# A 31-tap depthwise convolution, three of its eight channel chunks moved from TensorE to VectorE

## The chip, the core and the metric

The kernel runs on one core of a Trainium2 chip. The metric is the device time of one execution in microseconds (us); less is better. The core has a matrix engine (TensorE, PE in the profile, with its weight loads as PEld), a vector engine (VectorE, DVE), an activation engine (ScalarE, ACT), GpSimd (POOL) and SyncE (SP), which here only starts DMA transfers. Each engine runs its own program in order; they meet through semaphores.

## The reference, cut to what matters

The program is a small network on 256 tokens of 1024 channels, all in float32: a recurrent and pooling mixer, two cross attentions, two feed-forward blocks, one conformer convolution, then a block of dilated and windowed attention and a mixture of 32 experts. The change touches the conformer convolution alone:

```python
def causal_dwconv(x, w, b):          # w: [31, 1024]
    y = lax.conv_general_dilated(x, w[:, None, :], window_strides=(1,),
        padding=[(30, 0)], feature_group_count=1024, ...)
    return y + b

def conformer_conv(x, norm, w1, b1, dw_w, dw_b, ln_g, ln_b, w2, b2):
    h = rms_norm(x, norm) @ w1 + b1
    h = jax.nn.glu(h, axis=-1)
    h = causal_dwconv(h, dw_w, dw_b)
    h = jax.nn.silu(layer_norm(h, ln_g, ln_b))
    return h @ w2 + b2
```

Every channel of `h` is a sum of 31 shifted copies of itself, each times one weight of that channel. The layer norm behind it takes the mean over all 1024 channels, so it needs every channel's sum.

## The kernel before, in words

Activations lie transposed: 8 chunks of 128 channels on the partitions, 256 tokens along the free dimension. Weights come from memory in one long stream of slabs of 128 x 1024 float32 (512 KB). The phases are named in `PHASES`; those around the change are `pw1` (16 slabs, the two halves of the GLU), `k1` (8 slabs, the keys of the second cross attention), `cw` (the convolution's weights), `v1` (8 slabs, its values), `pw2` (8 slabs). Much later come `win`, `brd`, `brs`, `wout` (62, 4, 8 and 8 slabs), and then `moe`, the experts, fetched in pieces of 2 MB or 1 MB into a ring of places.

To keep float32 precision, most slabs are split in two: ScalarE copies a slab from `raw` to `wh` (line 773), and VectorE (line 1335) or GpSimd (line 1218), in turn by the number of the split, writes `wl = raw - wh`. TensorE then does three products (lines 2202 to 2204, 2347 to 2349) or two (2209, 2211). `split` is issued three slabs ahead of use. The convolution's slabs are not split.

SyncE's program loads slab after slab in order (line 646). `raw` has 12 slots, and a load waits until what used its slot is done: for a split slab, until its `wl` is written. From slab `SHORT0` = 276 to `SHORT1` = 348 only six slots are used, since the attention keeps its scores in the other six; from 348 all twelve are used again, and the load of slab `SHORT1 + HALF` = 354 waits until the attention's last head is out (`attn2_hi`). These numbers are places in the whole stream, whatever phase falls on them. Before the change `wout` is slabs 350 to 357 and `moe` begins at 358. Behind the last slab SyncE starts the expert loads; of these, numbers 5, 6 and 7 go to slots 0 to 3, 4 to 7 and 8 to 11 of `raw` and each first waits for the split of the last slab in these slots. Loads 0 to 4 have other places, mostly filled earlier.

The convolution before: VectorE writes the GLU's result into `hpad`, 30 zeros and 256 tokens for each chunk (line 1741). SyncE copies it by DMA into `shifted0` (chunks 0 to 4) and `shifted1` (chunks 5 to 7), 16 transfers each, with four shifted copies on 32-partition groups (line 658); it does so between two slab loads. `conv()` on TensorE then does 64 small matmuls a chunk (line 2385), ScalarE adds the bias and writes `cv` (line 969), and `ln_mean` (line 2367) sums the channels with a matmul against ones: chunks 0 to 5 inside `conv()`, chunks 6 and 7 behind the first `v1` slab, in `ln_hook`. VectorE takes the splits of `v1` 0 and 2 after the last `k1` result, ScalarE those of `v1` 0 to 3 ahead of the first `conv_out`. Then VectorE subtracts the mean (line 1749), and squares, scale and SiLU follow between the `v1` slabs.

`V.fence()` makes VectorE wait for its own last instruction; `V.fence(1)` for the one before that.

Of the kernel before, what the change touches and what calls it, by code (L numbers as in the profile page):

```python
# [34 lines left out]
ALU = mybir.AluOpType  # L35
AX = mybir.AxisListType

P = 128
# [17 lines left out]
TURNS, STEPS = 4, 8  # L56
CW = KC
EARLY_C = 5
XH = 4
POOLS = (2, 4, 8, 16)  # L60
# [17 lines left out]
for _name, _k in PHASES:  # L78
# [6 lines left out]
        ("a_lambda", 8), ("b_group_b", 4), ("b_scale", 4), ("c_norm", 8), ("c_b_pw1", 16),  # L85
        ("c_dw_b", 8), ("c_ln_g", 8), ("c_ln_b", 8), ("c_b_pw2", 8),
        ("xa_norm0", 8), ("xa_norm1", 8), ("mem_norm0", 8), ("mem_norm1", 8), ("f_norm0", 8), ("f_norm1", 8),
# [235 lines left out]
def program(nc, stream, experts, cols_in, konst_in, masks_in, x_in, mem_in, router_in, out):  # L323
    ctx = ExitStack()
    with ctx:
# [40 lines left out]
        shifted0 = sb("shifted0", "yh", 0, [P, EARLY_C, TURNS, T + CONV_C - TURNS + 1])  # L366
        shifted1 = sb("shifted1", "ah", 0, [P, KC - EARLY_C, TURNS, T + CONV_C - TURNS + 1])
        cv = sb("cv", "arena", 34, [P, KC, T])
# [190 lines left out]
        def shifted(c):  # L559

            return shifted0[:, c, :, :] if c < EARLY_C else shifted1[:, c - EARLY_C, :, :]

# [69 lines left out]
        def _(sp):  # L632
# [19 lines left out]
            def shift_out(lo, hi, dst, landed):  # L652

                n = T + CONV_C - TURNS + 1
                sp.wait_ge(S("glu_out"), hi)
                for turn in range(TURNS):
                    for b in range(P // 32):
                        sp.dma_start(dst[32 * turn:32 * turn + 32, :, b, :],
                                     hpad[32 * b:32 * b + 32, lo:hi, turn:turn + n]).then_inc(landed, 16)
# [5 lines left out]
            for s in range((early + 6) * RAW, late * RAW):  # L665
                load(At(s))
                if s == S0["k1"] + RAW - 4:
                    sp.wait_ge(S("conv_padding"), 1)
                    shift_out(0, EARLY_C, shifted0, S("shifted0_in"))
                if s == S0["k1"] + RAW + 1:  # L670
                    wait_slab(sp, At(S0["pw1"] + 15))
                    shift_out(EARLY_C, KC, shifted1, S("shifted1_in"))
            with sp.Fori(0, SHORT0 // RAW - late) as i:
# [85 lines left out]
        def _(act):  # L759
            A = Program(act, S("scalar_chain"))  # L760

            def split(s):

                if s.base >= S0["moe"] or unsplit(s.base):
                    return
                wait_raw(act, s)
                if S0["v1"] <= s.base < S0["v1"] + SPLIT:
                    wait_slab(act, s + -(SPLIT + CW))
                elif S0["q0"] <= s.base < S0["q0"] + SPLIT:
                    wait_slab(act, s + -(SPLIT + 12))  # L770
                elif s.base >= S0["gk"] + SPLIT:
                    wait_slab(act, s + -SPLIT)
                A.done(act.activation(wh[:, s.base % SPLIT, :], raw[:, slot_of(s.base), :], ACT.Copy), w_hi)  # L773
# [191 lines left out]
            for n in range(4):  # L965
                split(At(S0["v1"] + n))
            for c in range(KC):
                wait_slab(act, At(S0["cw"] + c))
                A.done(act.activation(cv[:, c, :], conv_acc(c)[:, 0:T], ACT.Identity, bias=col("c_dw_b", c)),
                       S("conv_out"))  # L970
# [356 lines left out]
        def _(dve):  # L1327
# [393 lines left out]
            V.done(dve.memset(hpad[:, :, 0:CONV_C - 1], 0.0), S("conv_padding"))  # L1721

            for n in range(24):
                if n == 2:
# [7 lines left out]
                if 2 <= n < 18:  # L1732
                    for k in ([0, 1, 2] if n == 2 else [n] if n < 16 else []):
# [3 lines left out]
                        if k % 2:  # L1737
                            dve.wait_ge(S("glu_tanh"), c + 1)
                            V.done(dve.tensor_scalar(tb, tb, 0.5, 0.5, ALU.mult, ALU.add))
                            V.fence()  # L1740
                            V.done(dve.scalar_tensor_tensor(hpad[:, c, CONV_C - 1:T + CONV_C - 1], ta, col("c_b_pw1", c), tb,
                                                            ALU.add, ALU.mult), S("glu_out"))
                if n >= 16:
                    col_out("k1", n - 16, k_t[:, n - 16, :])
            split(At(S0["v1"]))
            split(At(S0["v1"] + 2))
# [451 lines left out]
        def _(pe):  # L2198
# [165 lines left out]
            def ln_mean(c):  # L2364

                pe.wait_ge(S("conv_out"), c + 1)
                last = pe.matmul(acc[0][:, 0:T], ones[:], cv[:, c, :], start=(c == 0), stop=(c == KC - 1))
# [3 lines left out]
            def conv():  # L2371

                pe.wait_ge(acc_out, KC * ACCS["pw2"])
                pe.wait_ge(rstd_b_ready, NORMS["c"] + 1)
                for c in range(KC):
                    s = At(S0["cw"] + c)
                    if c in (0, EARLY_C):
                        pe.wait_ge(S("shifted1_in" if c else "shifted0_in"), 16 * TURNS * P // 32)
                    if c >= 3:
# [12 lines left out]
            def ln_hook(kk):  # L2392

                if kk == 0:
                    ln_mean(KC - 2)
                    ln_mean(KC - 1)
                if kk == 2:
# [659 lines left out]
def _layout(i):  # L3057
# [22 lines left out]
    def ffn(l):  # L3080
# [15 lines left out]
    rows = np.broadcast_to  # L3096
    cols = {"ab_norm": _channels(a["ab_norm"][0]), "a_conv_w": _taps(a["a_conv_w"][0]),
            "a_conv_b": _channels(a["a_conv_b"][0]), "a_gate_x_b": _channels(a["a_gate_x_b"][0]),
# [56 lines left out]
```

## Time and profile before

| | |
|---|---|
| median of 3 runs | 1645.63 us (1643.53 to 1646.65) |
| the profiled execution's own time | 1644.31 us |
| its span | 1642.5 us |
| PE busy | 1487.2 us, 91% |
| PEld busy | 1183.5 us, 72% |
| DVE busy | 792.5 us, 48% |
| ACT busy | 581.3 us, 35% |
| POOL busy | 462.9 us, 28% |
| mean granted TensorE clock | 0.965 of full speed |

The page cuts the span into 40 slices of 41 us; each digit is a busy share in tenths. In the timeline a row has the start in us, the duration in us (of the whole row, from its first start to its last end, where xN says that it merges N instructions), engine, line, operation, output and inputs with their shapes, and in brackets the idle time before it and what ended it. In the chain of waits a row is start, length, engine and line. In a table of windows the columns are: window, its length, then busy us (and count) of PE, PEld, DVE, ACT and POOL, the granted TensorE clock (1.00 is 2.4 GHz, 0.50 is 1.2 GHz), the DMA engines' busy share, and GB/s moved.

### The profile page before, as it was taken

The numbers are of one execution on the slowest core, as the hardware profiler recorded it, in microseconds if no ns is written. First come the engines' busy times: TensorE is split into PE (matmuls) and PEld (weight loads), VectorE is DVE, ScalarE is ACT, GpSimd is POOL, SyncE is SP. The second block draws the span as 40 slices with busy tenths as digits, with TensorE's granted clock in tenths as the row PEclk, the third lists the DMA queues.
The fourth block names the chain that finished last, engine by engine and source line by source line (L and its number), as shares of the span: only waits on it lengthen the run. The fifth ranks groups of instructions, "written<-read, shape, count | busy, mean of one in ns | idle before, by whom it ended". The sixth has DMA issues, their size and how long they took to land.

```text
span 1642.5 us, 26987 instructions
## 1 busy us (share of the span) xinstructions
PE 1487.2 (91%) x10586; PEld 1183.5 (72%) x10586; DVE 792.5 (48%) x1537; ACT 581.3 (35%) x977; POOL 462.9 (28%) x257
## 2 busy tenths in 40 slices
PE   7999999999999999999999999999997667666687
PEld 6898988999999688889999888888962212222155
DVE  2675357777775165477776863768730000000001
ACT  2372355444453365444445333556411000000001
POOL 0322334555543142355554544222200000000000
PEclk9999999999999999999999999999999788878899
DMA  7454634555559553455552576244699999999997
GB/s 302 146 216 161 217 110 146 185 187 181 190 173 243 192 174 116 141 168 189 182 190 91 179 268 199 97 167 168 254 404 424 424 424 423 428 423 425 424 424 314
DMA packets 78836, 401.14 MB, mean 244 GB/s; under 512 B 8336, under 2 KB 12816, under 8 KB 67088
## 3 DMA queue, kind: packets, MB, share of 16 engines
q1 hardware_dynamic: 77584, 395.54, 64.8%
q10 hardware_dynamic: 1152, 4.20, 0.7%
q8 instruction: 71, 1.16, 0.3%
q14 instruction: 29, 0.24, 0.0%
HBM read 394.01 MB, written 1.05 MB: 241 GB/s over the span
## 4 chain that ended last, share of the span: by engine, by line
PE 65%; issue 28%; DVE 5%; ACT 1%; POOL 1%; DMA 0%; DVEq 0%; SPq 0%; POOLq 0%; ACTq 0%
PE pw L2209 13%; PE pw L2211 7%; PE acc L2202 5%; PE acc L2203 5%; PE acc L2204 5%; PE pw L2525 4%; PE pw L2202 3%; PE pw L2204 3%; PE pw L2203 3%; PE acc L2216 3%; PE acc L2385 2%; PE pw L2298 1%; PE pw L2347 1%; PE pw L2349 1%; PE pw L2348 1%
## 5 line engine op out<-in xcount | busy, mean ns | idle before, releaser
L1218 POOL TENSOR_TENSOR wl<-raw,wh 128x1024 fp32r<-128x1024 f32 x157 | 385.0, 2453 | 586.0 <-ACT wh L773 582.8
L773 ACT ACTIVATE wh<-raw 128x1024 fp32r<-128x1024 f32 x314 | 329.7, 1054 | 270.4 <-PE pw L2211 87.8
L2209 PE MATMUL pw<-a_pair,wh 128*128 128x512 f32 x952 | 337.9, 398 | 6.1 <-DVE cf L1671 3.3
L2211 PE MATMUL pw<-a_pair,wl 128*128 128x256 f32 x952 | 266.6, 280 | 0.0
L1335 DVE TENSOR_TENSOR wl<-raw,wh 128x1024 fp32r<-128x1024 f32 x157 | 203.3, 1295 | 100.4 <-ACT wh L773 100.2
L2209 PEld LDWEIGHTS pw<-a_pair,wh 128*128 128x128 f32 x952 | 178.9, 188 | 48.6 <-DVE cf L1671 7.1
L2202 PE MATMUL acc<-yh,wh 128*128 128x256 f32 x672 | 192.1, 286 | 0.5 <-DVE wl L1335 0.5
L2203 PE MATMUL acc<-yh,wl 128*128 128x256 f32 x672 | 190.1, 283 | 0.0
L2204 PE MATMUL acc<-yl,wh 128*128 128x256 f32 x672 | 190.0, 283 | 0.0
L2211 PEld LDWEIGHTS pw<-a_pair,wl 128*128 128x128 f32 x952 | 179.7, 189 | 0.0
L1229 POOL TENSOR_TENSOR small<-small 128x2 f32<-128x2 f32 x12 | 12.1, 1007 | 509.8 <-DVE small L2186 442.1
L2202 PEld LDWEIGHTS acc<-yh,wh 128*128 128x128 f32 x672 | 128.1, 191 | 4.7 <-issue 2.4
L2203 PEld LDWEIGHTS acc<-yh,wl 128*128 128x128 f32 x672 | 128.2, 191 | 0.1
L2204 PEld LDWEIGHTS acc<-yl,wh 128*128 128x128 f32 x672 | 128.2, 191 | 0.0
L2202 PE MATMUL pw<-a_pair,wh 128*128 128x256 f32 x320 | 93.3, 291 | 1.5 <-DVE gt L1843 1.5
L2203 PE MATMUL pw<-a_pair,wl 128*128 128x256 f32 x320 | 90.5, 283 | 0.0
L2204 PE MATMUL pw<-a_pair,wh 128*128 128x256 f32 x320 | 90.4, 283 | 0.0
L2525 PE MATMUL pw<-x_gained,raw 128*128 128x256 f32 x320 | 74.3, 394 | 8.3 <-DMA raw<-in_stream 8.3
L2525 PEld LDWEIGHTS pw<-x_gained,raw 128*128 128x128 f32 x320 | 62.8, 198 | 18.1 <-issue 8.7
L2131 DVE COPY slot_gate<-pw 32x1 f32<-32x1 f32 x32 | 5.0, 155 | 139.4 <-ACT slots_to_tokens L1148 138.7
L2097 DVE TENSOR_TENSOR expert_out_lo<-pw,expert_out_hi 128x512 fp32r<-128x512 f32 x14 | 9.0, 686 | 124.1 <-ACT expert_out_hi L1115 124.1
L1287 POOL TENSOR_TENSOR yl<-hid,yh 128x256 fp32r<-128x256 f32 x48 | 44.9, 935 | 76.8 <-ACT yh L930 76.8
(378 smaller groups left out, 2616.5 us busy)
## 6 DMA issues: line engine op xcount, KB each, us to landing
raw<-in_stream SPq DMA_DIRECT2D x358, 512.0 KB, 3.5
raw<-in_experts SPq DMA_DIRECT2D x27, 2048.0 KB, 40.1
ring_w<-in_experts SPq DMA_DIRECT2D x18, 2048.0 KB, 33.3
ring_y<-in_experts SPq DMA_DIRECT2D x28, 1024.0 KB, 36.5
early_e<-in_experts SPq DMA_DIRECT2D x10, 2048.0 KB, 35.8
ring_a<-in_experts SPq DMA_DIRECT2D x10, 2048.0 KB, 36.3
ring_k<-in_experts SPq DMA_DIRECT2D x9, 2048.0 KB, 37.0
ring_b<-in_experts SPq DMA_DIRECT2D x10, 1024.0 KB, 34.5
```

The source lines that it names most:

```text
L773: A.done(act.activation(wh[:, s.base % SPLIT, :], raw[:, slot_of(s.base), :], ACT.Copy), w_hi)
L1218: G.done(pool.tensor_tensor(wl[:, s.base % SPLIT, :], raw[:, slot_of(s.base), :], wh[:, s.base % SPLIT, :].bitcast(F32), ALU.subtract), w_ ...
L1287: G.done(pool.tensor_tensor(yl[:, j % 4, :], hid[:, j % 2, :], yh[:, j % 4, :].bitcast(F32), ALU.subtract), S("ffn_hid_lo"))
L1335: V.done(dve.tensor_tensor(wl[:, s.base % SPLIT, :], raw[:, slot_of(s.base), :], wh[:, s.base % SPLIT, :].bitcast(F32), ALU.subtract), w_lo_v)
L2202: pe.matmul(dst, wh[:, s.base % SPLIT, w], hi, start=start, stop=False, **kw)
L2203: pe.matmul(dst, wl[:, s.base % SPLIT, w], hi, start=False, stop=False, **kw)
L2204: return pe.matmul(dst, wh[:, s.base % SPLIT, w], lo, start=False, stop=stop, **kw)
L2209: pe.matmul(bank[:, 0:2 * T], wh[:, s.base % SPLIT, w], pair, start=start, stop=False, skip_group_check=True)
L2211: return pe.matmul(bank[:, 0:T], wl[:, s.base % SPLIT, w], pair[:, 0, :], start=False, stop=stop, skip_group_check=True)
L2216: return pe.matmul(dst, raw[:, slot_of(s.base), n * P:n * P + P], src, start=start, stop=stop, **kw)
L2385: ins = pe.matmul(conv_acc(c)[32 * b:32 * b + 32, 0:T], raw[:, slot_of(s.base), w:w + 32], shifted(c)[:, b, TURNS * j:TURNS * j + T], star ...
L2525: last = pe.matmul(pw[u % 4][:, 0:T], raw[:, slot_of(n), k * P:k * P + P], ax[:, k, :], start=(k == 0), stop=(k == KC - 1))
```

## The change

Chunks 5, 6 and 7 of the convolution are summed by VectorE straight from `hpad`, 31 instructions a chunk; TensorE keeps chunks 0 to 4. The stream has three slabs fewer, so that all phases from `v1` on move down by three in it (`wout` becomes 347 to 354, `moe` begins at 355), while `SHORT0` and `SHORT1` come out as before. 93 columns of weights are added to `cols`. `glu_out` is renamed `conv_vector` and counts the three finished sums as well.

```diff
-CW = KC
+CW = 5
 EARLY_C = 5
+CONV_V = (5, 6, 7)
...
-        ("c_dw_b", 8), ("c_ln_g", 8), ...
+        ("c_dw_b", 8), ("c_dw_w", (KC - CW) * CONV_C), ("c_ln_g", 8), ...
...
             def shift_out(lo, hi, dst, landed):
-                sp.wait_ge(S("glu_out"), hi)
+                sp.wait_ge(S("conv_vector"), hi)
...
                 if s == S0["k1"] + RAW - 4:
                     sp.wait_ge(S("conv_padding"), 1)
                     shift_out(0, EARLY_C, shifted0, S("shifted0_in"))
-                if s == S0["k1"] + RAW + 1:
-                    wait_slab(sp, At(S0["pw1"] + 15))
-                    shift_out(EARLY_C, KC, shifted1, S("shifted1_in"))
...
                 if S0["v1"] <= s.base < S0["v1"] + SPLIT:
-                    wait_slab(act, s + -(SPLIT + CW))
+                    wait_slab(act, At(max(n for n in range(S0["cw"]) if n % SPLIT == s.base % SPLIT)))
...
-            for c in range(KC):
+            for c in range(CW):
                 wait_slab(act, At(S0["cw"] + c))
...
+            def tap_sum(c, k):
+                w = col("c_dw_w", (c - CW) * CONV_C + k)
+                if k == 0:
+                    return dve.tensor_scalar(cv[:, c, :], hpad[:, c, 0:T], w, col("c_dw_b", c), ALU.mult, ALU.add)
+                return dve.scalar_tensor_tensor(cv[:, c, :], hpad[:, c, k:k + T], w, cv[:, c, :], ALU.mult, ALU.add)
+
+            def tap_sums(lo, hi):
+                for k in range(lo, hi):
+                    for c in CONV_V:
+                        V.fence(1 if k else 0)
+                        V.done(tap_sum(c, k), S("conv_vector") if k == CONV_C - 1 else None)
...
                 if n >= 16:
                     col_out("k1", n - 16, k_t[:, n - 16, :])
+                if n >= 18:
+                    tap_sums(2 * n - 36, 2 * n - 34)
+            tap_sums(12, CONV_C)
             split(At(S0["v1"]))
             split(At(S0["v1"] + 2))
...
             def ln_mean(c):
-                pe.wait_ge(S("conv_out"), c + 1)
+                if c < CW:
+                    pe.wait_ge(S("conv_out"), c + 1)
+                else:
+                    pe.wait_ge(S("conv_vector"), c - CONV_V[0] + KC + 1)
...
             def ln_hook(kk):
                 if kk == 0:
-                    ln_mean(KC - 2)
-                    ln_mean(KC - 1)
+                    for c in range(CW - 2, KC):
+                        ln_mean(c)
```

## Rows read from the trace of the kernel before

**Rows 1.** The page's 40 slices, PE and DMA.
```profile
PE   7999999999999999999999999999997667666687
...
DMA  7454634555559553455552576244699999999997
```

**Rows 2.** Windows: the convolution, and the experts' stretch.
```profile
540.00:560.00 20.00, 20.00 (x328) 10.97 (x324) 2.11 (x1) 3.66 (x7) 4.25 (x2) 1.00 0.40 134
...
1210.00:1600.00 390.00, 273.07 (x1884) 106.43 (x1880) 23.77 (x74) 29.28 (x52) 0.00 (x0) 0.86 1.01 424
```

**Rows 3.** The chain of waits, 533 to 569 us: start, length, line.
```profile
533.28 10.50 PE acc L2385 x192
543.77 0.63 PE acc L2367 x2
544.40 3.59 PE acc L2385 x64
...
565.50 0.23 PE pw L2347
...
568.27 0.86 PE acc L2367 x4
```

**Rows 4.** The timeline of VectorE in the `k1` phase.
```profile
518.92 0.42 DVE L1410 COPY k_t<-pw 128x256 f32<-128x256 f32 x1 [2.46 <-PE pw L2204]
520.07 1.23 DVE L1335 TENSOR_TENSOR wl<-raw,wh 128x1024 fp32r<-128x1024 f32 x1 [0.73 <-ACT wh L773]
521.80 0.43 DVE L1410 COPY k_t<-pw 128x256 f32<-128x256 f32 x1 [0.50 <-PE pw L2204]
```

**Rows 5.** The timeline of VectorE: instructions and bursts like the new ones.
```profile
214.65 0.35 DVE L1584 TENSOR_SCALAR prob<-prob,small 128x256 f32<-128x256 f32 x1
...
587.55 1.42 DVE L1763 TENSOR_TENSOR yl<-cv,yh 128x256 fp32r<-128x256 f32 x4
...
616.82 3.25 DVE L1376 SCALAR_TENSOR_TENSOR a_pair<-x_res,cols,a_pair 128x256 fp32r<-128x256 f32 x8
```

**Rows 6.** The timeline of VectorE, an instruction beside one of GpSimd.
```profile
102.34 2.47 DVE L1525 SCALAR_TENSOR_TENSOR z<-diag,z 128x256 f32<-128x256 f32 x1
```

**Rows 7.** The timeline of GpSimd: the same moment, and around the convolution.
```profile
102.09 2.45 POOL L1218 TENSOR_TENSOR wl<-raw,wh 128x1024 fp32r<-128x1024 f32 x1 [4.08 <-ACT wh L773]
...
523.00 2.40 POOL L1218 TENSOR_TENSOR wl<-raw,wh 128x1024 fp32r<-128x1024 f32 x1 [3.36 <-ACT wh L773]
538.62 5.72 POOL L1218 TENSOR_TENSOR wl<-raw,wh 128x1024 fp32r<-128x1024 f32 x2 [13.23 <-ACT wh L773]
```

**Rows 8.** The timeline of ScalarE: its first split of a `v1` slab.
```profile
536.23 1.06 ACT L773 ACTIVATE wh<-raw 128x1024 fp32r<-128x1024 f32 x1 [13.31 <-DMA raw<-in_stream]
```

**Rows 9.** Windows of 1 us in the experts' stretch: PE idle, then its clock.
```profile
1254.00:1255.00 1.00, 0.00 (x0) 0.00 (x0) 0.00 (x0) 0.00 (x0) 0.00 (x0) 1.00 1.04 442
...
1261.00:1262.00 1.00, 1.00 (x12) 0.16 (x4) 0.00 (x0) 0.00 (x0) 0.00 (x0) 0.79 0.96 410
...
1265.00:1266.00 1.00, 0.84 (x4) 0.20 (x8) 0.00 (x0) 0.00 (x0) 0.00 (x0) 0.50 1.04 442
...
1268.00:1269.00 1.00, 1.00 (x8) 0.40 (x4) 0.00 (x0) 0.00 (x0) 0.00 (x0) 0.80 1.08 459
```

**Rows 10.** The timeline of SyncE: expert loads 3b (line 695), 6 and 7 (line 688).
```profile
1164.55 0.43 SPq L695 DMA_DIRECT2D ring_k<-in_experts  x1
...
1180.01 3.90 SPq L688 DMA_DIRECT2D raw<-in_experts  x2
```

**Rows 11.** The timeline of VectorE: its splits of `wout` 4 and 6.
```profile
1174.01 1.23 DVE L1335 TENSOR_TENSOR wl<-raw,wh 128x1024 fp32r<-128x1024 f32 x1
...
1180.12 3.42 DVE L1335 TENSOR_TENSOR wl<-raw,wh 128x1024 fp32r<-128x1024 f32 x1
```

**Rows 12.** Windows: two thin places in the expert transfers.
```profile
1179.00:1183.00 4.00, 4.00 (x36) 4.00 (x35) 4.00 (x2) 0.64 (x1) 3.46 (x2) 1.00 0.62 184
...
1206.00:1210.00 4.00, 4.00 (x44) 1.18 (x38) 0.00 (x0) 0.00 (x0) 0.00 (x0) 1.00 0.67 201
```

More of the change, by code:

```diff
@@ L85 @@
         ("a_lambda", 8), ("b_group_b", 4), ("b_scale", 4), ("c_norm", 8), ("c_b_pw1", 16),
-        ("c_dw_b", 8), ("c_ln_g", 8), ("c_ln_b", 8), ("c_b_pw2", 8),
+        ("c_dw_b", 8), ("c_dw_w", (KC - CW) * CONV_C), ("c_ln_g", 8), ("c_ln_b", 8), ("c_b_pw2", 8),
         ("xa_norm0", 8), ("xa_norm1", 8), ("mem_norm0", 8), ("mem_norm1", 8), ("f_norm0", 8), ("f_norm1", 8),
@@ L366, in program @@
         shifted0 = sb("shifted0", "yh", 0, [P, EARLY_C, TURNS, T + CONV_C - TURNS + 1])
-        shifted1 = sb("shifted1", "ah", 0, [P, KC - EARLY_C, TURNS, T + CONV_C - TURNS + 1])
         cv = sb("cv", "arena", 34, [P, KC, T])
@@ L559, in shifted @@
         def shifted(c):
-            return shifted0[:, c, :, :] if c < EARLY_C else shifted1[:, c - EARLY_C, :, :]
+            return shifted0[:, c, :, :]
         def conv_acc(c):
@@ L1741, in _ @@
                             V.done(dve.scalar_tensor_tensor(hpad[:, c, CONV_C - 1:T + CONV_C - 1], ta, col("c_b_pw1", c), tb,
-                                                            ALU.add, ALU.mult), S("glu_out"))
+                                                            ALU.add, ALU.mult), S("conv_vector"))
                 if n >= 16:
                     col_out("k1", n - 16, k_t[:, n - 16, :])
+                if n >= 18:
+                    tap_sums(2 * n - 36, 2 * n - 34)
+            tap_sums(12, CONV_C)
             split(At(S0["v1"]))
@@ L2374, in conv @@
                 pe.wait_ge(rstd_b_ready, NORMS["c"] + 1)
-                for c in range(KC):
+                for c in range(CW):
                     s = At(S0["cw"] + c)
-                    if c in (0, EARLY_C):
-                        pe.wait_ge(S("shifted1_in" if c else "shifted0_in"), 16 * TURNS * P // 32)
+                    if c == 0:
+                        pe.wait_ge(S("shifted0_in"), 16 * TURNS * P // 32)
                     if c >= 3:
@@ L3096, in _layout @@
     rows = np.broadcast_to
-    cols = {"ab_norm": _channels(a["ab_norm"][0]), "a_conv_w": _taps(a["a_conv_w"][0]),
+    cols = {"ab_norm": _channels(a["ab_norm"][0]), "a_conv_w": _taps(a["a_conv_w"][0]), "c_dw_w": _taps(a["c_dw_w"][0])[:, CW * CONV_C:],
             "a_conv_b": _channels(a["a_conv_b"][0]), "a_gate_x_b": _channels(a["a_gate_x_b"][0]),
```

## The prediction

> **What bounds the kernel now.** I read the page's slices first: PE stands at 9 tenths from slice 2 to slice 30, then falls to 6 and 7 while DMA stands at 9 [rows 1]. So there are two regimes, and the windows show them without rounding: 20.00 us of PE in 20 us at the convolution, and in the experts' stretch 273 of 390 us with DMA full at 424 GB/s [rows 2]. The chain of waits comes third: around the change it is TensorE alone, convolution, `ln_mean`, first `v1` slab [rows 3]. What shortens TensorE's work before about 1160 us should come out at the end, since the first expert transfers are started from there; what delays an expert transfer behind that point comes out too, as the DMA engines have no room to catch up.
>
> **The convolution on TensorE.** A chunk is 64 matmuls in 3.59 us (the first three 3.50 each), an `ln_mean` between chunks 0.63 [rows 3]. Chunks 0 to 4 and three `ln_mean` take 10.50 + 2 x 3.59 + 3 x 0.63 = 19.6 us, so TensorE is through at 533.28 + 19.6 = 552.8 instead of 565.50: 12.7 us freed. The other five `ln_mean` move behind the first `v1` slab, where two take 0.86 us [rows 3]: three more are 1.3 us, put ahead of everything that needs the mean.
>
> **What VectorE has to do first.** In the new program the splits of `v1` 0 and 2 stand behind all 93 tap instructions, and TensorE's first `v1` slab needs the first of them. So `v1` starts when VectorE has done its taps, whatever TensorE has gained. That date:
> - Price. No row has this exact line, but line 1376 has its form: two inputs in SBUF, a scalar from `cols`, 128x256, a satisfied wait before each. Eight take 3.25 us and one alone 0.48 (the median of the line), so the step is (3.25 - 0.48) / 7 = 0.396 us [rows 5]. `V.fence(1)` waits for the last but one, which ended before then (0.48 against 2 x 0.396), so I take 0.396. Lower bound: 0.336, the step of two-input instructions without a pointer scalar, (1.42 - 0.41) / 3, with 0.41 the median length of one of them [rows 5]. Upper bound 0.52: 0.48 and 0.04 if each waited for its forerunner. The three of k = 0 are fully fenced with two pointer scalars: 0.45 each, from 0.35 with one [rows 5].
> - GpSimd. An instruction of this form that met GpSimd's split took 2.47 us, and ended 0.27 after it [rows 6, 7]; alone it takes 0.42. So each GpSimd split costs the taps about 2 us. The Trainium skill (SBUF — State Buffer, Who interferes with whom) says that a VectorE instruction with two SBUF inputs and a GpSimd one that reads SBUF exclude each other whole, first come first served. By that the next point could also turn round, with GpSimd held off by a burst: a rival below.
> - The sum. `k1` 2 is out at 519.34 [rows 4]. GpSimd's split of `k1` 5 ends just then; first taps k = 0, 1: to 521.8. Split of `k1` 6 (1.22 us [rows 4]): to 523.0, copy of `k1` 3: 523.3. GpSimd's split of `k1` 7 holds until 525.4 [rows 7]; six taps, first ending at 525.7: 527.7. Copy and six taps (0.34 + 6 x 0.396 = 2.7): 530.4, and 533.1. Now GpSimd's split of `v1` 1 comes in, since ScalarE is no longer held by its slab: before, ScalarE waited for the transfer until 536.23 [rows 8], with SyncE's 16 `shifted1` transfers ahead of it; these are gone, and it now waits for `k1` 6 on TensorE, 530.4. That costs 1.9, in the round after the copy of `k1` 6: 537.7. The split of `v1` 3 falls into the last round: 542.3. 57 taps x 0.396 = 22.6: 564.9. Split of `v1` 0: 1.2. TensorE starts `v1` at 566.3 with 0.15 for the first round's longer k = 0, against 565.50: **+0.8 us**. The 12.7 us have become idle time of TensorE.
> - With the move of `ln_mean`, +1.3: the chain mean, squares, scale, SiLU, `pw2` behind it is unchanged and TensorE is fully busy beside it, so both wait for the same date.
>
> **The clock.** TensorE would idle from 552.8 to 566.3. In the experts' stretch two idle gaps of about 2 us each between short bursts (1253 to 1260) were followed by the granted clock falling to 0.50 at 1261.8; from its resumption at 1265.2 TensorE worked at 0.50 until 1268.8 [rows 9]. With 13.5 us idle I expect 1.2 GHz at the resumption, and full clock some 3.6 us later: half of that work is lost, **+1.8 us**. Bounds: 0 (the clock stays) to 3.5 (seven us at half, as in the whole of the low stretch there).
>
> **The places in the stream.** Three slabs fewer, but the six-slot stretch stays at 276 to 348. Now `wout` 0 to 6 fit before slab 354 and only `wout` 7 waits for the attention. Expert load 5 then waits for the split of `wout` 4 (slot 3) instead of `wout` 1: VectorE finishes it at 1175.2 [rows 11]; load 6 for the splits of `wout` 5 to 7 instead of 2 to 5: VectorE's of `wout` 6 ends at 1183.5 [rows 11], where load 6 was started at 1180.01 [rows 10]. Load 7 waits for nothing more and follows. Ahead of load 5 lie only 1 slab, half of load 3 and half of load 4 (2.5 MB, 6 us) and load 5 itself takes 5 us at 424 GB/s: from 1177 to 1182, done before load 6. So the stream behind starts 3.5 us later than before. Part comes back: the expert queue ran thin at 1206 to 1210, 201 instead of 424 GB/s, 2.1 us' worth [rows 12], as the next place was freed by TensorE at 1207; with a queue 3.5 us longer there is no such gap. **+1.4 us.** Bounds: +3.5, and -3.7 if the 1.5 MB of stream that no longer come behind the attention count in full.
>
> **Costed at nothing.** The five `conv_out` of ScalarE (TensorE idles beside them), 1.5 MB of stream and 1.7 MB of shifted copies (DMA share 0.40 there [rows 2]), SyncE's wait for `pw1` 15 (it only held loads), the 48 KB more of `cols` at the start (0.1 us at 424 GB/s; I add it).
>
> **Sum.** 0.8 + 1.3 + 1.8 + 1.4 + 0.1 = +5.4 us on the profiled execution's 1644.31, so 1649.7; the median of the runs lies 1.3 higher: **1651.0 us**.
>
> **Rivals.**
> - Shorter taps, not slower than before. The step is 0.336, the row without a pointer scalar [rows 5]: 90 x 0.06 = 5.4 us back, 1645.6. It decides from 0.337 down, and the change would be faster by over 0.2% below 0.30. Against it: 0.396 in the nearest form. The Trainium skill (VectorE: DVE Perf Modes, The TRN2 errata) gives 58 + 256 cycles at 0.96 GHz for a fixed cost of an SBUF instruction, an estimate of 0.327 us; by that the time would be about 1644.8.
> - Longer taps. Each starts when its forerunner has ended, 0.484: 90 x 0.088 = +7.9, 1659. Against it: in the burst of line 1376 they overlap. The same page (The DRAIN you can't avoid) has the next instruction wait until the pipe is empty, which is this case; the burst of eight speaks against it.
> - GpSimd is held off by bursts: the two `v1` splits cost VectorE nothing (-3.7) and come behind the taps, in time for `v1` 1 and 3: 1647.3. For it: instructions that overlap leave no gap. Against: a copy from PSUM stands between bursts of six.
> - The queue gains: load 5 is not late and 1.5 MB are saved, -3.7 - 1.4: 1645.9. Against: the wait is in SyncE's order, and the split of `wout` 4 stands behind the fifth sum on VectorE.
>
> **Chances.** My case 0.60 (1648.0 to 1654, a twentieth of it under the bound), longer taps 0.14, shorter taps 0.12 (0.07 of it faster), held off 0.08, the queue 0.06. The range 1646.5 to 1657 leaves out the longer taps at full price and half of the shorter. A difference under 0.2%, 3.3 us, can't be told from none. So slower 0.57 + 0.14 = 0.71, same 0.03 + 0.05 + 0.08 + 0.06 = 0.22, faster 0.07.
>
> **What would show it.** In the changed kernel's timeline of VectorE: 57 taps from about 542 to 565 in steps of 0.40; PE idle before the first line 2347 for some 13 us, with VectorE's line 1335 as releaser; that line's start near 566; a granted clock of 0.50 around it; `pw2` and all behind it shifted by about 4 us until 1160; SyncE's load 6 3.5 us later against the `wout` phase, a DMA gap before it and none at 1207. I am wrong if TensorE's first `v1` product comes before 563, or if the shift at 1160 and that at the end differ by more than 3 us.

## The result, and the profile after

The changed kernel takes 1651.22 us (median of 8 runs, 1649.33 to 1652.99), the kernel before 1645.74 beside it: a ratio of 1.0035 [1.0026, 1.0044], 5.5 us slower. Run once more in a later comparison it took 1650.64 against 1643.38, ratio 1.0040 [1.0026, 1.0054]. The profiled execution took 1652.99 us (span 1651.2), the longest of the eight, so its span, 8.7 us over that of before, overstates the difference. The later one's profiled execution has a span of 1648.8 and is the median of its runs.

The page after: PE is busy 1476.4 us (1487.2 before), DVE 834.0 (792.5). TensorE is busy for 10.8 us less and the program is longer. Against [rows 1], PE is lower in two slices: 6 instead of 9 in the 14th, where the clock stands at 8, and 6 instead of 7 in the 34th. DMA differs in five slices, most in the 13th and 14th (7 and 3 instead of 9 and 5).

```profile
PE   7999999999999699999999999999997666666687
...
PEclk9999999999999899999999999999999888888799
DMA  7464634555557353355552576244599999999997
```

The timeline of VectorE after, from the last `k1` results to the mean; it answers to [rows 4] and to the prices of [rows 5]:

```profile
519.17 0.42 DVE L1407 COPY k_t<-pw 128x256 f32<-128x256 f32 x1 [2.46 <-PE pw L2218]
519.63 1.32 DVE L1724 TENSOR_SCALAR cv<-hpad,cols 128x256 f32<-128x256 f32 x3
...
523.52 4.39 DVE L1725 SCALAR_TENSOR_TENSOR cv<-hpad,cols,cv 128x256 f32<-128x256 f32 x6
...
530.88 2.45 DVE L1725 SCALAR_TENSOR_TENSOR cv<-hpad,cols,cv 128x256 f32<-128x256 f32 x6
...
533.59 6.37 DVE L1725 SCALAR_TENSOR_TENSOR cv<-hpad,cols,cv 128x256 f32<-128x256 f32 x6
...
540.22 25.02 DVE L1725 SCALAR_TENSOR_TENSOR cv<-hpad,cols,cv 128x256 f32<-128x256 f32 x63
565.15 2.36 DVE L1332 TENSOR_TENSOR wl<-raw,wh 128x1024 fp32r<-128x1024 f32 x2
574.18 2.74 DVE L1763 SCALAR_TENSOR_TENSOR cv<-acc,cv 128x256 f32<-128x256 f32 x8 [6.67 <-PE acc L2384]
```

63 taps run without a break in 25.02 us: the step is (25.02 - 0.48) / 62 = 0.396 us. Six take 2.45 us alone, 4.39 with one of GpSimd's splits (its split of `k1` 7) and 6.37 with two, so a split costs the taps 1.94 to 1.96 us. The two that the 6.37 us hold are in GpSimd's timeline (compare the last line of [rows 7]); the second line is the first of them by itself, from a shorter window:

```profile
531.89 6.20 POOL L1215 TENSOR_TENSOR wl<-raw,wh 128x1024 fp32r<-128x1024 f32 x2 [6.24 <-ACT wh L770]
...
531.89 3.68 POOL L1215 TENSOR_TENSOR wl<-raw,wh 128x1024 fp32r<-128x1024 f32 x1 [6.24 <-ACT wh L770]
```

That split has a record of 3.68 us, where one alone has 2.40. It was ready at 531.89, in the middle of six taps, and those six still took their 2.45 us. It got through only when they were done and VectorE's copy from PSUM came, at 533.25: GpSimd was held off for 1.3 us. From there on VectorE waited for GpSimd.

TensorE in its timeline is then idle for 13.4 us, and VectorE's split releases it:

```profile
552.40 0.70 PE L2384 MATMUL acc<-cv,ones 128*128 128x256 f32 x2
566.52 0.77 PE L2361 MATMUL pw<-wh,m_pair 128*128 128x512 f32 x1 [13.43 <-DVE wl L1332]
```

Windows of the changed kernel, first around that idle time, then in the expert loads (compare [rows 12]). The clock is 0.51 in the last 8 us of the wait, 0.50 in the work up to 571, and 1.00 only from about 571.9, 5.3 us after the work began at 566.52 (0.57 over the microsecond from 571):

```profile
558.00:566.00 8.00, 0.00 (x0) 0.00 (x0) 8.00 (x20) 0.00 (x0) 0.00 (x0) 0.51 0.00 0
566.00:571.00 5.00, 4.48 (x11) 3.54 (x12) 1.51 (x2) 0.00 (x0) 0.00 (x0) 0.50 0.69 233
571.00:572.00 1.00, 1.00 (x4) 0.81 (x3) 0.00 (x0) 0.00 (x0) 0.00 (x0) 0.57 0.97 373
572.00:577.00 5.00, 5.00 (x24) 4.18 (x24) 2.82 (x9) 3.42 (x9) 0.00 (x0) 1.00 0.29 115
1175.00:1181.00 6.00, 6.00 (x53) 6.00 (x52) 5.93 (x9) 1.89 (x4) 2.02 (x1) 1.00 0.01 3
1181.00:1187.00 6.00, 6.00 (x53) 6.00 (x52) 5.68 (x6) 3.36 (x5) 4.77 (x2) 1.00 0.93 351
1187.00:1190.00 3.00, 3.00 (x28) 3.00 (x27) 2.03 (x6) 0.00 (x0) 0.20 (x1) 1.00 0.34 66
1190.00:1213.00 23.00, 22.99 (x183) 20.39 (x185) 14.33 (x57) 7.61 (x20) 0.73 (x1) 0.93 1.00 417
```

In the chain of waits the first `v1` slab takes from 566.52 to 571.98, where the five `ln_mean` begin (two took 0.86 in [rows 3]):

```profile
571.98 2.16 PE acc L2384 x10
```

SyncE's queue after: the three expert loads into `raw` (5, 6, 7), and the load into the first expert place that TensorE's expert work frees, `early_e`. It answers to [rows 10].

```profile
1180.06 9.12 SPq L685 DMA_DIRECT2D raw<-in_experts  x3
...
1213.08 0.33 SPq L685 DMA_DIRECT2D early_e<-in_experts  x1
```

Three dates make a ruler for all that follows: the first use of the mean, the attention's last output, and that first freed place. Of before, its timeline:

```profile
569.17 2.74 DVE L1749 SCALAR_TENSOR_TENSOR cv<-acc,cv 128x256 f32<-128x256 f32 x8 [27.06 <-PE acc L2367]
...
1161.28 0.38 ACT L1024 ACTIVATE yh<-pw 128x256 fp32r<-128x256 f32 x1 [1.01 <-PE pw L2689]
...
1206.98 0.33 SPq L688 DMA_DIRECT2D early_e<-in_experts  x1
```

After, the attention's last output:

```profile
1165.97 0.39 ACT L1021 ACTIVATE yh<-pw 128x256 fp32r<-128x256 f32 x1 [1.00 <-PE pw L2706]
```

The mean is used 5.0 us later (574.18), the attention is out 4.7 later, the first place comes free 6.1 later, and the end is 8.7 later.

### The profile page after: what moved, and what is told of

It is laid out like the page before. It is cut to its first block, busy times and chain, and to the rows that moved or that the text cites. A ratio compares the mean times of both kernels' runs of the same rounds, so it can differ in the third digit from the quotient of the medians.

```text
span 1651.2 us, 26673 instructions
## 1 busy us (share of the span) xinstructions
PE 1476.4 (89%) x10394; PEld 1180.2 (71%) x10394; DVE 834.0 (51%) x1630; ACT 581.4 (35%) x974; POOL 462.7 (28%) x257
## 4 chain that ended last, share of the span: by engine, by line
PE 62%; issue 28%; DVE 7%; ACT 1%; POOL 1%; DMA 0%; DVEq 0%; SPq 0%; POOLq 0%; ACTq 0%
PE pw L2223 13%; PE pw L2225 7%; PE acc L2216 5%; PE acc L2217 4%; PE acc L2218 4%; PE pw L2542 4%; PE pw L2216 3%; PE pw L2218 3%; PE pw L2217 3%; PE acc L2230 3%; DVE cv L1725 3%; PE pw L2361 1%; PE pw L2312 1%; PE pw L2362 1%; PE pw L2363 1%
## 5 line engine op out<-in xcount | busy, mean ns | idle before, releaser
L2826 PE MATMUL pw<-raw,gathered 128*32 128x512 f32 x304 | 44.7, 720 | 26.6 <-DMA raw<-in_experts 26.6
```

The costliest lines, as they stand in the source:

```text
L2826: ins = pe.matmul(pw[bank + h][rows, :], stationary(e), expert_slab(m, e)[:, 512 * h:512 * h + 512], start=first, stop=last, skip_group_ch ...
```

## The experiments

The same dates, read from each timeline (us), with one more ahead of them, and the end counted from the attention. "Over before" is the difference of the medians, each beside its own runs of before (1645.74 for the change; 1644.29 for e1 to e4; 1643.38 for the change again, e5, e6 and e7; 1644.06 for e8, e9 and e10). The last column gives the 95% interval of the ratio; the ratio itself says a little else than the medians do, 5.8 us for the change and 6.6 for the change again.

The first date, the copy of `k1` 2's result ahead of the first tap, is a gauge. All changed kernels with three chunks have the same work up to there, and it lies between 517.88 and 519.41 in their traces. So a single date of one trace can carry up to 1.5 us that is no edit's doing. The distance from this copy carries less: to the mean's use it is 54.6 to 55.0 us in the four traces that are alike up to there (the change twice, e1, e2), and 50.3 before.

| kernel | copy of `k1` 2 | mean used | attention out | first place free | span | attention to end | over before | ratio |
|---|---|---|---|---|---|---|---|---|
| before | 518.92 | 569.17 | 1161.28 | 1206.98 | 1642.5 | 481.2 | | |
| the change | 519.17 | 574.18 | 1165.97 | 1213.08 | 1651.2 | 485.2 | +5.5 | 1.0026 to 1.0044 |
| the change again | 518.58 | 573.50 | 1165.06 | 1212.17 | 1648.8 | 483.7 | +7.3 | 1.0026 to 1.0054 |
| e1, old places | 518.38 | 573.24 | 1166.59 | 1212.28 | 1648.0 | 481.4 | +4.1 | 1.0015 to 1.0036 |
| e2, loads in another order | 518.26 | 572.85 | 1164.39 | 1211.47 | 1647.7 | 483.3 | +6.4 | 1.0028 to 1.0055 |
| e3, clock kept | 517.88 | 570.41 | 1161.94 | 1207.63 | 1645.4 | 483.5 | +4.1 | 1.0016 to 1.0035 |
| e4, splits first | 519.15 | 569.72 | 1162.30 | 1209.38 | 1645.8 | 483.5 | +3.5 | 1.0015 to 1.0036 |
| e5, mean later | 519.41 | 573.24 | 1162.52 | 1208.21 | 1646.4 | 483.9 | +4.4 | 1.0013 to 1.0031 |
| e7, before with 3 slabs fewer | 518.97 | 569.22 | 1161.04 | 1206.75 | 1644.8 | 483.8 | +3.0 | 1.0007 to 1.0025 |
| e10, e5 and old places | 518.12 | 571.66 | 1160.68 | 1206.39 | 1642.1 | 481.4 | +0.1 | 0.9992 to 1.0010 |
| e6, two chunks | 519.08 | 561.75 | 1153.58 | 1199.29 | 1636.7 | 483.1 | -5.8 | 0.9947 to 0.9974 |
| e9, e6 and old places | 518.11 | 561.21 | 1154.23 | 1199.93 | 1635.4 | 481.2 | -8.4 | 0.9938 to 0.9965 |
| e8, e6 and e2 | 518.30 | 560.98 | 1152.61 | 1198.31 | 1633.4 | 480.8 | -8.2 | 0.9941 to 0.9968 |

From this copy to the attention it takes 642.4 us before, 646.8 and 646.5 in the two traces of the change: 4.1 to 4.4 us more. The change again was expected at 5.0 to 6.0 us over before and came at 7.3; its trace has 483.7 us behind the attention, near the 483 thought possible, though the late first place was there again.

### e1: the old places in the stream

The theory: the cost is 4 us before the attention (a late start, a slow clock, five `ln_mean`) and 1 to 3 behind it, since the stream has three slabs fewer. Here the eight slabs stay and the last three are passed over.

```diff
+CS = KC            # slabs of the convolution in the stream
...
+                wait_emptied(pe, USE0["v1"] - 4)
+                for c in range(CW, CS):
+                    s = At(S0["cw"] + c)
+                    wait_raw(pe, s)
+                    pe.matmul(pw[USE0["v1"] % 4][0:32, 0:32], raw[:, slot_of(s.base), 0:32], ...)
```

> The changed kernel with the stream's old places: slabs 5 to 7 of the convolution are still loaded (filled with zeros) and each gets one 32x32 matmul whose result nothing uses, so that wout is again slabs 350 to 357. Theory (the shift of places makes expert loads 5 and 6 late): load 6 starts right behind the split of wout 5 again, no empty stretch of the expert transfers at 1175 to 1181, and the time is 1.4 to 3 us under the changed kernel's 1651.2, so 1648.5 to 1650. Rival (the DMA engines catch up anyway, the whole loss is at the convolution): 1651, no difference. At 1160 us both expect the same shift of 4.7 us against the kernel before.

1648.36 us, +4.1 where the change had +5.5 and +7.3. From the attention to the end it takes 481.4 us, as before. The thin place of [rows 12] is back as well. The attention comes no earlier than with the change, and even 1.6 to 1.8 us later counted from the mean's use. That is no price of the old places as far as the trace tells: the granted clock is 0.50 for some 3.4 us from 1032 with TensorE busy, half of which is 1.7 us, and neither trace of the change has such a fall there. This execution is the longest of e1's eight, 1.5 us over their median. Windows of e1:

```profile
1170.00:1190.00 20.00, 19.54 (x163) 19.34 (x162) 19.08 (x31) 7.76 (x13) 7.74 (x4) 1.00 0.93 359
1210.00:1215.00 5.00, 5.00 (x48) 1.68 (x51) 0.00 (x0) 0.71 (x2) 0.00 (x0) 1.00 0.70 246
...
1032.00:1035.00 3.00, 3.00 (x17) 2.19 (x18) 1.26 (x3) 0.27 (x1) 2.35 (x1) 0.50 0.02 5
```

### e2: the three loads in another order

The places stay new, and the expert loads go to slots 8 to 11 first, which are free earlier.

```diff
-raw[:, 0:4, :], raw[:, 4:8, :], raw[:, 8:12, :],
+raw[:, 8:12, :], raw[:, 0:4, :], raw[:, 4:8, :],
...
-                for slot in range(4 * (m - 5), 4 * (m - 5) + 4):
+                for slot in {5: range(8, 12), 6: range(4), 7: range(4, 8)}[m]:
```

> The changed kernel, only the three places in raw that expert loads 5, 6 and 7 take are turned round: load 5 takes slots 8 to 11 (free once the attention is out), load 6 slots 0 to 3, load 7 slots 4 to 7. Theory (late expert loads cost one for one, as DMA is full from there to the end): load 5 starts at about 1168 instead of 1180, 2 MB or 4.9 us of transfer more are done by 1188, of which the thin place at 1206 to 1210 takes up to 2 back: 3 to 5 us under the changed kernel, 1646.5 to 1648.5. Rival (experts' stretch bound by TensorE at some point, so an earlier queue is worth nothing): 1651.

A miss: 1650.68 us, +6.4. The first load does start early, but what the queue gains it loses again; windows of e2:

```profile
1166.00:1185.00 19.00, 18.54 (x155) 18.34 (x154) 17.37 (x27) 8.82 (x14) 8.98 (x4) 1.00 0.92 365
1185.00:1190.00 5.00, 5.00 (x44) 5.00 (x43) 2.40 (x6) 0.00 (x0) 0.57 (x1) 1.00 0.52 161
...
1205.00:1215.00 10.00, 9.99 (x88) 5.90 (x90) 3.75 (x16) 1.20 (x2) 0.00 (x0) 1.00 0.60 223
```

From 1205 to 1215 the queue is short of 10 x (1 - 223 / 424) = 4.7 us' worth, waiting for the first freed place at 1211.47. This fits two bounds behind the attention, the loads' date and the first freed place, with nothing gained by a queue that is early for the second. In that trace this place also comes 47.1 us behind the attention, against 45.7 before, since the granted clock fell to 0.51 from 1198 to 1201. In e8, where it did not fall, the same order of loads gave 480.8 us from the attention to the end.

### e3: the clock kept up

54 matmuls whose result is not used fill TensorE's wait.

```diff
             conv()
+            wait_emptied(pe, USE0["v1"] - 4)
+            for _ in range(54):
+                pe.matmul(pw[USE0["v1"] % 4][:, :], mh[:, 0, 0:P], mh[:, 0:2, :], start=True, stop=True, ...)
             values(...)
```

> The changed kernel with 54 matmuls of 128x512 (0.228 us each, 12.3 us, result overwritten) between the convolution and the first v1 slab, so that TensorE is busy while it would wait for the taps. Theory (2.7 us of the loss are the first v1 slab at 1.2 GHz): the 12 products of v1 0 take 2.8 us instead of 5.5, line 1763 starts 2.7 us earlier, total 2.7 us less, 1648.5. Rival (the wait and not the clock is the loss; the lower clock is hidden by what follows): the mean's date moves but the end does not, 1651.

1648.39 us. Windows and timeline of e3: the clock stays at 1.00, and the first `v1` slab goes from 565.21 to 568.05, where the changed kernel had 566.52 to 571.98.

```profile
553.00:566.00 13.00, 11.88 (x53) 9.50 (x52) 13.00 (x30) 0.00 (x0) 0.00 (x0) 1.00 0.07 27
566.00:571.00 5.00, 5.00 (x24) 4.22 (x23) 0.79 (x3) 1.19 (x2) 0.00 (x0) 1.00 0.95 333
```

```profile
565.21 0.47 PE L2361 MATMUL pw<-wh,m_pair 128*128 128x512 f32 x1 [1.12 <-DVE wl L1332]
...
568.05 2.32 PE L2384 MATMUL acc<-cv,ones 128*128 128x256 f32 x10
```

The slab is 2.6 us shorter (2.84 against 5.46). The mean is used 3.8 us earlier than in the change's first trace, but 1.3 of that stood already at the copy of `k1` 2. Counted from that copy, the attention is 2.4 to 2.7 us earlier than in the two traces of the change. The medians give 1.4 (against +5.5) to 3.2 (against +7.3), around the 2.7 expected.

### e4: the splits ahead of the taps

```diff
-            tap_sums(12, CONV_C)
             split(At(S0["v1"]))
             split(At(S0["v1"] + 2))
+            tap_sums(12, CONV_C)
```

> The changed kernel with the splits of v1 0 and 2 ahead of the last 57 taps instead of behind them. Theory (TensorE waits because the split stands behind the taps in VectorE's program): v1 0 starts at 553 right behind the convolution, then TensorE waits in the mean's matmul for chunk 5 until the taps end at about 567.6; the mean is ready at 569 to 570 (3 to 5 matmuls, some at 1.2 GHz) instead of 574.2: 4 to 5 us less, 1646.5 to 1647. Rival (VectorE's total is what counts, order is nothing: splits and taps take the same time in sum): 1651.

1647.80 us, +3.5: less gained than expected, though the mean's date, 569.72, is the one expected. `v1` starts at 552.73, but the wait is only moved: TensorE now idles 10 us in front of the mean's sums, and the clock is at 0.50 again when it resumes. Timeline of e4:

```profile
566.76 2.93 PE L2384 MATMUL acc<-cv,ones 128*128 128x256 f32 x6 [10.06 <-DVE cv L1725]
```

The mean is used at 569.72, 0.6 us after before, and the attention is 1.0 late. Of the 3.3 us between the spans, the other 2.3 lie behind the attention (483.5 against 481.2).

### e5: the mean used later, and TensorE's work put ahead of it

```diff
...
             split(At(S0["v1"]))
             split(At(S0["v1"] + 2))
-            tap_sums(12, CONV_C)
+            tap_sums(12, 26)
+            split(At(S0["v1"] + 4))
+            tap_sums(26, CONV_C)
...
-            values(S0["v1"], USE0["v1"], mh, ml, 0, ln_hook, ln_column)
-            values(S0["v1"], USE0["v1"], mh, ml, 1)
+            values(S0["v1"], USE0["v1"], mh, ml, 0)
+            for c in range(CW - 2, KC):
+                ln_mean(c)
+            values(S0["v1"], USE0["v1"], mh, ml, 1, ln_hook, ln_column)
```

ScalarE's splits of `v1` 5 to 7 and the sums of squares on TensorE move along with it.

> The changed kernel, only with the order changed: the splits of v1 0 and 2 ahead of the 57 last taps and that of v1 4 among them, the whole first half of v1 ahead of the mean's matmuls, the squares' sums behind v1 4 and the spread behind v1 5. Theory (the loss was TensorE waiting for taps with work at hand): TensorE does v1 0 to 3 from 553 to 564, the taps end at about 568.5, mean at 570, sums of squares at 574, pw2 begins about 1.4 us before that of the kernel before; behind the attention 2.3 us are lost as in the changed kernel: 0 to 1 us over the kernel before, so 1644.3 to 1645.3 beside its 1644.3. Rival (the taps' end plus the norm's chain sets it, whatever TensorE has done before): the norm's chain starts 1 us later than before and the time is 3 to 4 us over the kernel before.

1647.75 us, +4.4: a miss, and more than the rival's 3 to 4. The taps end at 571.0 and not at 568.5, and the mean is used 4.1 us later than before. Yet the attention is only 1.2 us late, as the first half of `v1` now lies in front of the mean, so the rival's reason, that TensorE's work ahead counts for nothing, is not right either. Behind the attention 2.7 us are lost, where 2.3 were expected; e10 takes these away.

This trace shows best how a run of taps and a GpSimd split meet. Timeline of VectorE in e5, then of GpSimd:

```profile
545.12 16.70 DVE L1726 SCALAR_TENSOR_TENSOR cv<-hpad,cols,cv 128x256 f32<-128x256 f32 x42
561.74 1.21 DVE L1333 TENSOR_TENSOR wl<-raw,wh 128x1024 fp32r<-128x1024 f32 x1
562.88 8.13 DVE L1726 SCALAR_TENSOR_TENSOR cv<-hpad,cols,cv 128x256 f32<-128x256 f32 x15
```

```profile
560.06 5.12 POOL L1216 TENSOR_TENSOR wl<-raw,wh 128x1024 fp32r<-128x1024 f32 x1 [21.70 <-ACT wh L770]
```

GpSimd's split is there at 560.06. The 42 taps keep their step (41 x 0.396 + 0.48 = 16.7), VectorE's own split takes its 1.21 us, and only behind that does GpSimd get through, 2.7 us late; then the taps lose 2.1 us (8.13 for 15, against 14 x 0.396 + 0.48 = 6.0).

### e7: before, with three slabs fewer

The kernel before with its whole convolution on TensorE, and only five of its slabs in the stream. Chunks 5 to 7 use the fifth slab's weights again, so the output is not the reference's; the amount and order of work are as before.

```diff
 CW = KC
+CS = 5
...
-("cw", CW)
+("cw", CS)
...
-                    s = At(S0["cw"] + c)
+                    s = At(S0["cw"] + min(c, CS - 1))
```

> The kernel before with all eight chunks on TensorE, but only five slabs of convolution weights in the stream: chunks 4 to 7 all use the fifth slab, so the output differs from the reference; work and order are else as before. It isolates the shift of the later places by three. Theory: no change until 1161; load 5 starts at 1175 instead of 1166, load 6 at 1183.6 instead of 1180; 1.4 to 2.3 us over the kernel before. Rival (the places cost nothing, all 5.5 us come from the convolution): equal to the kernel before within 0.5 us.

1646.39 us, ratio 1.0016 [1.0007, 1.0025]: +3.0 us for the places alone by the medians, 2.6 by the ratio, with 1.2 to 4.1 as its interval. The attention is out at 1161.04, 0.2 us before that of before, and the end is 2.3 later. SyncE's queue in e7, then its windows:

```profile
1175.10 9.08 SPq L689 DMA_DIRECT2D raw<-in_experts  x3
```

```profile
1170.00:1175.00 5.00, 5.00 (x44) 5.00 (x43) 4.96 (x7) 1.67 (x3) 2.07 (x1) 1.00 0.13 52
...
1180.00:1185.00 5.00, 5.00 (x44) 5.00 (x43) 4.05 (x6) 0.00 (x0) 2.22 (x1) 1.00 0.49 177
1205.00:1210.00 5.00, 5.00 (x52) 1.49 (x48) 0.00 (x0) 0.47 (x1) 0.00 (x0) 1.00 0.99 416
```

Two holes, in front of load 5 and of load 6, in place of the thin places of [rows 12]. The saved 1.5 MB do not pay for them.

### e10: e5 with the old places

The edits of e5 and of e1 together.

> Three chunks on VectorE with the later use of the mean, and the old places in the stream. Without the places the first freed expert place came at 1208.21 (before: 1206.98) and the end 438.2 us behind it (before: 435.5). If both costs of the change are then accounted for (the date of the sums on VectorE, and the places), this one is 1.2 us over before, 1.0 to 2.0, with the end 435.5 to 436 us behind the first freed place. Rival: the cost of three chunks lies in something else that the kernels with old places share (the small copies of cols, contention), and it stays 3 us or more over before.

1644.15 us, ratio 1.0001 [0.9992, 1.0010]: no difference to before can be told, where 1.0 to 2.0 us were expected. Timelines of e10, VectorE's last taps and TensorE's wait for them:

```profile
561.27 8.15 DVE L1727 SCALAR_TENSOR_TENSOR cv<-hpad,cols,cv 128x256 f32<-128x256 f32 x15
571.66 0.76 DVE L1767 SCALAR_TENSOR_TENSOR cv<-acc,cv 128x256 f32<-128x256 f32 x2 [2.23 <-PE acc L2386]
```

```profile
568.69 2.93 PE L2386 MATMUL acc<-cv,ones 128*128 128x256 f32 x6 [4.37 <-DVE cv L1727]
```

The attention is 0.6 us earlier than before, but the copy of `k1` 2 is 0.8 earlier already. So the two costs, the taps' date and the places, account for the change within what the runs can tell, and nothing is gained from the 12.7 us freed on TensorE: the taps still end too late for it.

### e6, e9 and e8: two chunks instead of three

VectorE has 62 taps, and `shifted1` with its transfers comes back for chunk 5. e9 keeps the eight slabs as in e1, e8 has e2's order of loads.

```diff
-CW = 5
+CW = 6
-CONV_V = (5, 6, 7)
+CONV_V = (6, 7)
...
+                if s == S0["k1"] + RAW + 1:
+                    wait_slab(sp, At(S0["pw1"] + 15))
+                    shift_out(EARLY_C, CW, shifted1, S("shifted1_in"))
```

> The change with two chunks on VectorE instead of three (chunks 6 and 7, 62 taps), chunk 5 back on TensorE with a second group of shifted copies, two slabs fewer in the stream. Theory (VectorE has room for about 60 taps before TensorE is through with the convolution): taps and the split of v1 0 end at 556, TensorE goes from the convolution into v1 at 557.1 with no wait and no lower clock, the mean is used first at 561.6 (569.2 before): 7.6 us less by 1160; behind the attention 1.5 to 2.3 are lost through the places (load 6 waits for wout 7 there too): 5 to 6 us under the kernel before, 1638.5 to 1639.3 beside 1644.3. Rival (VectorE's sums cost more than TensorE's chunks at any number): not under the kernel before.

> Two chunks on VectorE, and the eight slabs of the convolution kept in the stream (the last two only passed over by one 32x32 matmul each), so that wout and the experts keep their places. The two-chunk kernel without them had the first freed expert place 7.7 us earlier than before (1199.29 against 1206.98) and ended 437.4 us behind it, against 435.5 before. If the renumbering costs what lies between these (the three-slab form of it cost 2.3 us of span by itself), this one ends 1.9 us earlier than the two-chunk kernel: span 1634.8, about 7.5 us under before. Rival: the queue behind the experts is full anyway once the first place comes free this early, and the places give nothing: 5.8 us under before, as without them.

> Two chunks on VectorE, the new places, and the three expert loads that go into raw taken in the other order (slots 8 to 11 first), so that load 5 waits for an earlier split. With three chunks this order gave nothing (+6.4 against +5.5 and +7.3 for the change itself). If the end lies about 436 us behind the first freed place whenever the queue is not the longer one, this gives 1199.3 + 436 = 1635.3 of span, some 1.4 us less than the two-chunk kernel (7.2 under before). Rival: the other order only moves the gap to 1185 to 1190, as it did with three chunks, and the time is that of the two-chunk kernel or up to 1 us more (5 to 6 under before).

e6: 1637.62 us, ratio 0.9961, 5.8 us under before. e9: 1635.70, ratio 0.9952 [0.9938, 0.9965], 8.4 us under; e8: 1635.84, ratio 0.9954 [0.9941, 0.9968], 8.2 us under. In all three the taps are done while TensorE is still in its sixth chunk, and TensorE waits for nothing of them; in e6 the split behind them is done about 0.9 us before TensorE uses it. Timeline of VectorE in e6, then of TensorE in e9:

```profile
533.82 20.96 DVE L1729 SCALAR_TENSOR_TENSOR cv<-hpad,cols,cv 128x256 f32<-128x256 f32 x42
554.71 2.34 DVE L1336 TENSOR_TENSOR wl<-raw,wh 128x1024 fp32r<-128x1024 f32 x2
561.75 2.74 DVE L1767 SCALAR_TENSOR_TENSOR cv<-acc,cv 128x256 f32<-128x256 f32 x8 [4.70 <-PE acc L2388]
```

```profile
556.43 0.50 PE L2366 MATMUL pw<-wh,m_pair 128*128 128x512 f32 x1
```

`v1` starts at 556.43 instead of 565.15, the attention is out 7.1 us earlier and the end comes 7.1 us earlier (medians: 8.4). e9 against e6 gives the places' price a third time: 1.9 us from the attention to the end, 2.6 by the medians over before. e8 gets the same without the two dead slabs in the stream, by the order of the loads.

## Why the prediction held, step by step

- **VectorE has its taps to do first.** Right: step 0.396 us as taken, 1.94 us for a split of GpSimd where 2 were taken, `v1` at 566.52 where 566.3 was said. In one detail it went another way: both of GpSimd's `v1` splits fell into the round before the last (6.37 us), and the last round had none. The row of 63 is that last round of six and the 57 behind it, which by the step began at 542.6, with 542.3 said. So the rivals on the taps' price both fall. The Trainium skill (VectorE: DVE Perf Modes, The TRN2 errata) would have the step at about 0.327 us, an estimate from its cycles; the trace has 0.396.
- **GpSimd and the taps.** The rival that has GpSimd held off was half right, and so was what I had against it. A burst did hold it off: in all eight traces with three chunks on VectorE the first `v1` split that met a burst has a record of 3.68 to 3.89 us instead of 2.40, and in e5 a later one has 5.12. But in the change the copy from PSUM between two bursts let it in, as I had said, so both splits still cost the taps their price, and the time of that rival did not come. The Trainium skill (SBUF — State Buffer, Who interferes with whom) has the two exclude each other whole; the trace agrees, with 1.94 us lost for a split of 2.40. "First come, first served", which the prediction took from there, the trace does not bear out: the split was there at 531.89, and the three taps of the burst that started after it ran first.
- **The move of `ln_mean`, +1.3.** Right: 2.16 - 0.86 = 1.3.
- **The clock, +1.8.** The mechanism was right, the size too small. The first slab takes 5.46 us instead of 2.77: +2.7. I took full clock 3.6 us after the resumption; it came 5.3 us after, near 571.9. e3 gives 2.6 for the slab.
- **The places, +1.4.** The mechanism was right (load 6 is issued at 1188.37, 22.4 us behind the attention, where it was 18.7: 3.7 later, with 3.5 said), the size too small: from the attention to the end 483.1 to 483.9 us in six of the seven traces with the new places and the old order of loads (485.2 in the seventh, the profile of the change), against 481.2 to 481.4 in the four with the old ones, so 1.7 to 2.7 us; e7 alone has 3.0 by its medians. The working followed the date of load 6 and took off the thin place. It named the late load 5 but gave the hole in front of it no price. It is issued 14.1 us behind the attention where it was 5.1, so the rival of the queue that gains falls too. In e7, 13.66 MB are still to be fetched after 1600 us, before 13.21: 1.1 us of the 2.6. The rest lies behind the last transfers, and I have not followed it.
- **Costed at nothing.** The 0.1 for `cols` is not shown. The copy of `k1` 2 is 0.25 us later than before in the first trace, 0.34 earlier in the second, and from 1.0 earlier to 0.5 later in the other kernels with the same 93 columns.
- **The sum.** +5.4 forecast, +5.5 and +7.3 measured. Counted from the copy of `k1` 2, the terms of the trace are 0.8 for the start of `v1`, 1.3 and 2.7, and 1.7 to 2.7 behind the attention: 6.5 to 7.5. Two of my terms, the clock and the places, were too small, and nothing in the sum made up for them. So the agreement of 5.4 with the first comparison is in part luck; the second lies nearer to the terms.
- **What would make me wrong.** I wrote that the shifts at 1160 and at the end may not differ by more than 3 us. In the profiled execution they do: 4.7 and 8.7. In the second trace they differ by 2.5 (3.8 and 6.3). So by my own sign the first trace says wrong and the second does not. The places' undersized term is one part; the last 1.5 us (485.2 against 483.7) are in the profile of the longest run alone. That profile has one more stretch of low clock than the second, at 0.50 around 1235; whether it made the 1.5 us is not shown, and e3, with one near 1229, has 483.5.

What stays open: in four traces of changed kernels (the change twice, e2, e4) the granted clock falls to 0.50 for some 3 us between 1196 and 1204 while TensorE is busy, and the first place comes 47.1 us behind the attention instead of 45.7; in the other nine the clock does not fall there and it is 45.7. The window of the change:

```profile
1200.00:1203.00 3.00, 3.00 (x15) 2.91 (x14) 2.55 (x16) 2.33 (x4) 0.00 (x0) 0.50 0.99 408
```

The fall in e1 at 1032 is of the same length. The one near 1200 shows no cost at the end in e4 and the change again (483.5 and 483.7 us behind the attention, as without it). What calls these falls up was not tried. Nor was it tried why, in the kernels with two chunks, GpSimd's splits got in among the taps with records of 2.39 to 2.66 us, hardly held off. The runs do not settle either whether the change costs 5.5 or 7.3 us: the two intervals overlap from 4.3 to 7.2.

## What to carry over

Work taken off the bounding engine is only worth what its new owner delivers in time: multiply count by step, add what shares its ports, and compare with the date at which the freed engine arrives. Three chunks (93 taps, 37 us) miss that date and lose 5.5 to 7.3 us; two (62 taps, 25 us) meet it and gain 5.8. An edit that shortens a shared stream also moves every phase behind it against boundaries at fixed numbers: here that cost 2 to 3 us. With two chunks, keeping the places or turning the order of three loads gave it back, 8.4 and 8.2 us under before; with three chunks the turned order gave nothing (e2). And before two traces are compared date by date, look at a date that the edit cannot have moved: here it scattered by 1.5 us.

## What the runs showed of the hardware

- 63 `SCALAR_TENSOR_TENSOR` of 128x256 float32, all from SBUF, run in steps of 0.396 us although each is 0.48 long and waits for the one before the last: consecutive instructions overlap by 0.08 us.
- A run of such instructions held off a GpSimd `TENSOR_TENSOR` (128x1024 float32, 2.40 us alone) that was ready in the middle of it: its record is 3.68 us in the change and 5.12 in e5, while the taps kept their step. It got through only at or behind VectorE's next instruction of another kind, and then cost the taps 1.94 to 2.1 us. With two chunks on VectorE it was hardly held off; the cause of the difference is open.
- After 13.4 us without work TensorE resumed at a granted clock of 0.50 and stayed there for 5.3 us of work; in e10 it resumed at 0.50 after 4.4 us of idle time too. Filling the 13.4 us with 54 unused products kept it at 1.00 (e3).
- The clock fell to 0.50 for some 3 us near 1200 in the change's profile, and at 1032 in e1's, with TensorE busy during the fall; the cause is open.
